# Layer C of a fused four-layer kernel: the products of head group 0 one projection quarter later in three engine queues

### What does this kernel compute?

```python
def hgrn2_chunkwise(q, k, v, log_f):
    """S_t = diag(f_t) S_{t-1} + k_t v_t^T with k_t = 1 - f_t, o_t = S_t^T q_t"""
    ...
        attn = jnp.einsum("bhld,bhlsd,bhsd->bhls", q_, pair_decay, k_)
        o = jnp.einsum("bhld,bhdv->bhlv", qd_, state) + jnp.einsum("bhls,bhsv->bhlv", attn, v_)
        state = gl_[..., :, None] * state + jnp.einsum("bhld,bhlv->bhdv", kd_, v_)
...
def hgrn2_mixer(u, w_in, lower_bound, norm_gain, w_out):
    q, f, i, gate = jnp.split(u @ w_in, [C_K_TOTAL, 2 * C_K_TOTAL, 2 * C_K_TOTAL + C_MIX], axis=-1)
    ...
    o = hgrn2_chunkwise(...)                       # 8 heads of 128 features
    y = head_rms_norm(o, norm_gain) * jax.nn.silu(gate)
    return y @ w_out
```

### What does the change do?

Group 0's diagonal and first level stand behind quarter 14 and not 13, its further levels and its output product one quarter later each, and the steps of VectorE and ScalarE that belong to them follow. Group 1 stays. Where the two groups shared quarters 18 to 20 on TensorE they now share 18 to 21. The order in which the weight pieces are split (`act_split`, `dve_split`) is not edited, so at s = 14 VectorE's two splits no longer have the diagonal and the level's two multiplies ahead of them.

```diff
 def pe_c():
-            if s == 13:
+            if s == 14:
                 pe.wait_ge(dve, "ev", "C", 1)
                 pe_c_diag(0)
-            if 13 <= s <= 20:
-                pe_c_step(s - 13, 0)
+            if 14 <= s <= 21:
+                pe_c_step(s - 14, 0)
...
-            if s == 22:
+            if s == 23:
                 pe_c_out(0)
...
 def act_c():
-            elif s in (19, 24):
+            if s in (20, 24):
                 g = s // 24
                 act_c_near(g)
                 act_c_kept(FAR, g)
-            if s in (20, 25):
+            if s in (21, 25):
                 act_c_kept(LAST, s // 25)
-            elif s in (21, 26):
+            elif s in (22, 26):
                 act_c_att1(s // 26)
...
-            if s == 23:
+            if s == 24:
                 act_c_square(0)
-            elif s == 24:
+            elif s == 25:
                 act_c_rstd(0)
...
 def dve_c():
-            if s in (14, 19):
+            if s in (15, 19):
                 dve_c_diag(s // 19)
-            if 14 <= s <= 20:
-                dve_c_right(s - 13, 0)
-                dve_c_left(s - 13, 0)
+            if 15 <= s <= 21:
+                dve_c_right(s - 14, 0)
+                dve_c_left(s - 14, 0)
...
-            if 14 <= s <= 18:
-                dve_c_kept(s - 14, 0)
+            if 15 <= s <= 19:
+                dve_c_kept(s - 15, 0)
...
-            if s == 23:
+            if s == 24:
                 dve_c_sums(0)
-            elif s == 25:
+            elif s == 26:
                 dve_c_heads(0)
```

### Where does the old version spend its time?

The page is one execution under the profiler, slowest core; times in us unless marked ns, Lnnn a source line. Parts: engine busy times, 40 slices in busy tenths (PEclk is TensorE's granted clock), DMA queues, the critical chain, the costliest instruction groups (busy, mean ns, idle before and its releaser), DMA issues.

```text
span 943.3 us, 17189 instructions
## 1 busy us (share of the span) xinstructions
PE 935.0 (99%) x6988; PEld 813.6 (86%) x6988; DVE 757.4 (80%) x1215; ACT 623.3 (66%) x1045; POOL 15.5 (2%) x28
## 2 busy tenths in 40 slices
PE   9999999999999999999999999999999999999997
PEld 7878889988889987889888888899888898888886
DVE  5887678556867998787999888877976789988885
ACT  6666776447766775578766666677456777666664
POOL 0000000000000000000000000004000000000000
PEclk9999999999999999999999999999999999999999
DMA  8734454743354544355576655644445636765561
GB/s 312 250 116 146 145 178 140 225 149 114 90 179 113 156 117 129 93 174 162 178 223 223 182 187 191 201 135 157 158 129 163 202 125 209 224 202 184 195 191 55
DMA packets 44654, 158.07 MB, mean 168 GB/s; under 512 B 4896, under 2 KB 6432, under 8 KB 44576
## 3 DMA queue, kind: packets, MB, share of 16 engines
q1 hardware_dynamic: 43568, 154.29, 52.0%
q0 software_dynamic: 576, 2.10, 0.7%
q10 hardware_dynamic: 432, 0.59, 0.2%
HBM read 155.91 MB, written 1.05 MB: 166 GB/s over the span
## 4 chain that ended last, share of the span: by engine, by line
PE 89%; ACT 5%; DVE 4%; DMA 1%; issue 0%; SPq 0%; ACTq 0%; DVEq 0%
PE psum L433 87%; PE psum L442 2%; ACT w_hi L398 1%; ACT scr L3163 1%; DMA x_res<-in_x 1%; DVE scr L3173 1%; DVE w_lo L411 1%; ACT normed L574 0%; ACT w_early L398 0%; DVE scr L3481 0%; ACT u_both L2985 0%; DVE scr L3155 0%; DVE scr L3149 0%; ACT L3273 0%; DVE feat L3475 0%
## 5 line engine op out<-in xcount | busy, mean ns | idle before, releaser
L411 DVE TENSOR_TENSOR w_lo<-raw,w_hi 128x1024 fp32r<-128x1024 f32 x241 | 290.7, 1219 | 43.8 <-ACT w_hi L398 43.3
L398 ACT ACTIVATE w_hi<-raw 128x1024 fp32r<-128x1024 f32 x241 | 249.6, 1052 | 41.7 <-PE psum L433 33.4
L433 PE MATMUL psum<-w_hi,u_hi 128*128 128x512 f32 x336 | 135.2, 403 | 0.3 <-DVE u_lo L659 0.2
L433 PE MATMUL psum<-w_hi,u_lo 128*128 128x512 f32 x336 | 130.9, 390 | 0.0
L433 PE MATMUL psum<-u_both,w_hi 128*128 128x512 f32 (+1 forms) x544 | 125.6, 378 | 0.3 <-ACT w_hi L398 0.3
L433 PEld LDWEIGHTS psum<-u_both,w_hi 128*128 128x128 f32 x544 | 97.6, 188 | 20.2 <-ACT w_hi L398 2.0
L433 PE MATMUL psum<-w_lo,u_hi 128*128 128x512 f32 x336 | 103.9, 390 | 0.0
L433 PE MATMUL psum<-u_hi,w_hi 128*128 128x256 f32 x320 | 81.7, 288 | 0.0
L433 PE MATMUL psum<-u_lo,w_hi 128*128 128x256 f32 x320 | 80.0, 283 | 0.0
L433 PEld LDWEIGHTS psum<-w_hi,u_hi 128*128 128x128 f32 x336 | 63.0, 188 | 14.8 <-issue 2.5
L433 PEld LDWEIGHTS psum<-w_lo,u_hi 128*128 128x128 f32 x336 | 63.0, 188 | 14.1 <-DVE w_lo L411 0.3
(11 more groups left out here) (339 smaller groups left out, 1593.0 us busy)
## 6 DMA issues: line engine op xcount, KB each, us to landing
raw<-in_pieces SPq DMA_DIRECT2D x287, 512.0 KB, 3.7
post_gain<-in_norm_gains POOLq DMA_DIRECT2D x4, 512.0 KB, 4.1
x_res<-in_x SPq DMA_DIRECT2D x4, 256.0 KB, 5.5
const<-in_table SPq DMA_DIRECT2D x1, 928.0 KB, 6.5
out_x<-x_res SPq DMA_DIRECT2D x1, 512.0 KB, 2.6
cols<-in_cols SPq DMA_DIRECT2D x1, 384.0 KB, 4.2
raw<-in_pieces ACTq DMA_DIRECT2D x1, 256.0 KB, 4.3
raw<-in_pieces SPq DMA_DIRECT2D x1, 256.0 KB, 4.0
```

Of the source, the lines that this page charges most:

```text
L398: act.q.activation(w_hi[slot[i]][:, :], raw[i % RAW][:, :], ACT.Copy).then_inc(act.done, act.mark("hi", i))
L411: dve.q.tensor_tensor(w_lo[slot[i]][:, :], raw[i % RAW][:, :], w_hi[slot[i]][:, :].bitcast(F32), ALU.subtract).then_inc(dve.done, dve.mark ...
L433: return pe.q.matmul(o, lhs, rhs, start=start, stop=stop, **kw)
```

### What were the times without the change?

| what | before |
|---|---|
| time, median of 3 runs | 945.18 us (944.78 to 945.43) |
| span of the profiled execution | 943.3 us |
| TensorE (PE) busy | 935.0 us, 99% |
| VectorE (DVE) busy | 757.4 us, 80% |
| ScalarE (ACT) busy | 623.3 us, 66% |
| chain that ended last | PE 89%, ACT 5%, DVE 4% |
| granted TensorE clock | full in all 40 slices |

### What happened to the run time?

Change in run time: +0.14%.

| what | before | after |
|---|---|---|
| time, median of 21 runs each | 944.87 us (944.42 to 945.82) | 946.23 us (945.65 to 947.21) |
| ratio to before | | 1.0014, 95% interval 1.0008 to 1.0020 |
| span of the profiled execution | 943.3 us | 944.8 us |

What follows compares the result with a forecast made beforehand. TensorE, busy for 99% of the span, was taken to bound the kernel. Quarter 14's 0.85 us loss less 0.1 us for one interruption fewer gave about +0.7 us on 945.18 us: 945.9 us, range 945.0 to 946.9.

Steps and rivals of the forecast that it cites:

- The old wait goes: Layer C, first level of group 0: TensorE's 0.50 us wait for VectorE's product of queries and gates goes.
- Quarter 14 waits for its weights: Quarter 14 waits some 1.3 us for `w_lo` after its `w_hi` matmuls; through diagonal and first level, 0.85 us later.
- I expect no new wait: The rest moves from one quarter to the next with the same work, with no new wait there.
- one interruption fewer: One projection quarter fewer is interrupted by a level, estimated to save 0.1 us.
- The strongest way to a slower end: Quarter 21: VectorE has two more multiplies of 0.69 us; if TensorE waited for all of that, 947.3 us.

### Why was the prediction right, and what it left out?

The main cause of the 1.36 us (946.23 against 944.87 us) is that quarter 14 of the projection lost what had covered the making of its weights; the rest is a new wait of TensorE for its own instructions. In the profiles the two cost 0.80 us and 0.53 to 0.72 us. The forecast, 945.9 us with no change beyond 0.2%, had the first and not the second.

- **The old wait goes.** The forecast said that the 0.50 us which the first level of group 0 waited for VectorE's product of queries and gates would disappear. It did: no such wait is left in the profile after.
- **Quarter 14 waits for its weights.** Forecast: without the diagonal and the level in between, quarter 14 starts at once, and its `w_lo` products wait until VectorE, busy with the same chain of work as before, delivers at about 660.8 us. Quarter 14, the diagonal and the first level would then be done at 664.2 instead of 663.34 us. Measured: the `w_lo` products start at 660.75 us, and the three pieces of work are done, with the next quarter starting, at 664.10 us. The changed program ran 0.03 to 0.04 us ahead of the old one up to here, so the loss is 0.80 us where 0.85 us was forecast. One detail was missed: ScalarE rounds the `w_hi` of that quarter behind its activation of the queries, from 658.16 us, so most of the idle time (1.06 us) is ahead of the first products and 0.28 us ahead of the `w_lo` products. The sum was right because the `w_lo` came last. With both weights made ahead of ScalarE's activation of the queries and VectorE's product of queries and gates, and nothing else altered, both waits vanished and the kernel took 943.82 us beside 944.94 us of the kernel before, while the change as it is took 946.46 us there. So this wait is the main cause.
- **"I expect no new wait" was the step that failed.** A gap of 0.72 us (0.53 us in a second profile) opened behind quarter 18, within the diagonal of group 1, where no engine held TensorE up. With the 0.80 us it makes 1.52 us, and from quarter 13 to the layer's last product chain the matmul timeline of after falls back by 1.51 us against that of before (from 0.03 us ahead to 1.48 us behind); the 0.1 us that one interruption fewer was to save is not seen separately. So the sum lacked a term of +0.5 to +0.7 us: it gave +0.7 us, and the change cost +1.36 us, nearly twice as much.
- **That the time itself came out only 0.33 us from the forecast is in part luck.** The forecast started from 945.18 us, the median of three runs of the kernel before; the median of 21 runs is 944.87 us. The 0.31 us by which the start was too high hid about half of the missing term. That the change stays within 0.2% does not hang on this: 1.36 us is 0.14%.
- **What the gap is.** TensorE waits for the next block of its instruction stream. In six profiles (two of the change, one each with the weights made earlier, with group 1's diagonal behind another quarter, and with 64 and 32 products on constants added ahead) all eight gaps of this kind stand ahead of a recorded instruction whose number is 193 modulo 256, and end 1.28 to 1.49 us after a 16,384 byte transfer on the instruction queue. Over all seven profiles no block of 256 began earlier than 1.28 us after its transfer. When the diagonal was moved to another quarter, the gap did not follow it but stayed at instruction 10433, in another level; when 128 instructions were added ahead, it left the diagonal. The Trainium skill, in the section "Instruction fetch mechanics" of Runtime: NRT & Kernel Launch, says that an engine's instruction memory is refilled in 16 KiB blocks of 256 instructions and that crossing a boundary is mostly hidden. The size agrees with the transfers here (55 of them, 0.90 MB), and so does the period of 256. Mostly hidden holds as well: 371 of 379 blocks began without a gap that the profiles list. The other eight cost 0.22 to 3.24 us.
- **Why it appears with the change.** Before, the instruction 10433 was needed 5.46 us after the first one of its preceding block (673.08 to 678.54 us), and its block had landed at 675.83 us. After the change that stretch holds the end of a level, one projection quarter and 111 small matmuls, TensorE was through with it in 4.28 us (674.92 to 679.20 us), and the block was usable only after 5.01 us. A run of small matmuls needs about 10 ns for each load and matmul (a level's 64 pairs took 0.67 us, from 659.60 to 660.27 us before), and a group's shift by one quarter changes both the length of such runs and which of their instructions begins a block.
- **The strongest way to a slower end did not happen.** The forecast feared that the multiplies of both groups in quarter 21 (two more of 0.69 us) would hold TensorE up, for 947.3 us. After the change VectorE starts them at 689.10 us without waiting, and TensorE shows no wait for VectorE there.

What stays open is why the block's transfer begins 1.8 to 2.7 us after TensorE has entered the block before, as it did at seven of the eight gaps. In the stretch 677.5 to 678.6 us of the changed kernel the instruction packet was the only DMA packet, so other traffic did not share that stretch with it; what came ahead of it was not tried apart. How long the gap becomes from one execution to the next is open too: with the weights made earlier it was 0.25 us, and 0.47 us of the 2.6 us by which that kernel is faster than the change as it is comes from there.

### What carries over to other kernels?

Before a piece of work is taken out from between two others, ask what it covered: a stretch that seems to be in the way can be the time in which the next operand is made, and then the operand has to be made earlier too, which here turned 1.5 us of loss into 1.1 us of gain (medians; the interval of the gain is 0.1 to 1.8 us). When a profile shows an idle engine with no releaser in a run of very short instructions, count its instructions and compare the gaps of several variants: if they keep their number modulo a block (256 recorded instructions here) and not their place in the work, the instruction stream is the limit. Moving the run or the block boundary then changes the wait, but not always for the better: with 128 instructions added ahead, the gap of 0.5 to 0.7 us became one of 0.22 and one of 3.24 us.

### What did the runs show of the hardware?

The price of a block boundary depends on where it falls. With 32 products on constants added ahead, two boundaries fell into one run of 192 small matmuls, and TensorE waited 3.24 us at the second: it had entered the block before at 678.44 us and got the next at 682.98 us, 4.54 us later, while the 256 instructions of the block before were done in 1.30 us. In the other profiles with a gap in that run the way from the first instruction of a block to a usable next one was 4.54 to 5.05 us.

After that gap the granted clock fell as well. TensorE by stretches in that kernel (stretch, us, busy of PE, PEld, DVE, ACT, POOL, granted clock, DMA share, GB/s):

```profile
676.00:679.00 3.00, 3.00 (x121) 2.34 (x122) 1.83 (x3) 0.80 (x1) 0.00 (x0) 1.00 0.35 138
679.00:683.00 4.00, 0.76 (x88) 0.67 (x78) 1.62 (x3) 0.26 (x1) 0.00 (x0) 1.00 0.34 121
683.00:685.00 2.00, 2.00 (x21) 1.68 (x21) 1.61 (x3) 0.00 (x0) 0.00 (x0) 0.53 0.03 8
685.00:687.00 2.00, 2.00 (x7) 1.53 (x7) 1.36 (x3) 0.92 (x3) 0.00 (x0) 0.61 0.19 16
687.00:690.00 3.00, 3.00 (x105) 2.37 (x104) 1.51 (x3) 2.21 (x6) 0.00 (x0) 1.00 0.52 169
```

TensorE had been busy for 0.76 of 4 us, then ran for some 3 us at about half of its clock, which is its level of 1.2 GHz, and was back at 2.4 GHz by 687 us. Quarter 19 took 4.47 us there (683.27 to 687.74) where it took 2.95 us in the changed kernel (680.76 to 683.71), so the clock added 1.5 us to a 3.24 us wait. After the gaps of 0.22 to 0.77 us no such stretch was seen.
